# Gate and up products of a feed-forward layer by Strassen's scheme, in a one-layer decoder kernel

**Profile.** One profiled execution on the slowest core, in us unless ns is written; L12 is line 12 of the kernel. 1 busy time (PEld: TensorE's weight loads), 2 busy tenths in 40 slices (PEclk: granted clock), 3 DMA queues, 4 the chain that ended last, 5 costly groups with the idle time before them and its releaser, 6 DMA issues.

```text
span 1587.4 us, 30857 instructions
## 1 busy us (share of the span) xinstructions
PE 1513.2 (95%) x13038; PEld 1409.4 (89%) x13038; DVE 776.5 (49%) x1414; ACT 406.3 (26%) x690; POOL 243.3 (15%) x283
## 2 busy tenths in 40 slices
PE   6999999998999799979989999999999999999995
PEld 6899998997998566558779999999999999999995
DVE  6439887613777446556632332424234242333426
ACT  5322221222222325445542111121111111111112
POOL 4143000005986222200010000000000000000004
PEclk9999999998999889989999999999999999999998
DMA  6122111212332335352212011120111112011122
GB/s 211 61 57 44 40 40 42 55 40 73 93 103 88 103 90 147 121 172 94 94 39 69 27 54 41 54 67 26 55 40 41 49 45 66 28 53 41 40 107 107
DMA packets 115647, 111.79 MB, mean 70 GB/s; under 512 B 15404, under 2 KB 104999, under 8 KB 115496
## 3 DMA queue, kind: packets, MB, share of 16 engines
q1 hardware_dynamic: 88274, 96.54, 19.1%
q10 hardware_dynamic: 24006, 12.12, 2.9%
q0 software_dynamic: 3232, 1.17, 0.6%
HBM read 97.17 MB, written 12.96 MB: 69 GB/s over the span
## 4 chain that ended last, share of the span: by engine, by line
PE 50%; DVE 4%; ACT 2%; issue 1%; DVEq 0%
PE mf_ps L2661 30%; PE mf_ps L2668 15%; PE mf_ps L2621 3%; PE mf_ps L2649 1%; DVE h_lo L2487 1%; ACT h_hi L2384 1%; ACT mo_buf L194 1%; DVE mo_buf L2559 0%; DVE ff_scaled L2531 0%; DVE mo_x L2563 0%; ACT mo_buf L2441 0%; PE mf_ps L2689 0%; DVE ff_acc L2524 0%; PE mf_ps L2631 0%; DVE ff_w_lo L2494 0%
## 5 line engine op out<-in xcount | busy, mean ns | idle before, releaser
L2524 DVE TENSOR_TENSOR ff_acc<-ff_acc,mf_ps 128x344 f32<-128x344 f32 x264 | 135.3, 513 | 184.4 <-PE mf_ps L2668 184.2
L2661 PE MATMUL mf_ps<-h_lo,ff_w_hi 128*128 128x344 f32 x1008 | 213.8, 320 | 0.0
L2661 PE MATMUL mf_ps<-h_hi,ff_w_hi 128*128 128x344 f32 x1008 | 213.6, 320 | 0.0
L2661 PE MATMUL mf_ps<-h_hi,ff_w_lo 128*128 128x344 f32 x1008 | 212.7, 319 | 0.0
L2668 PE MATMUL mf_ps<-ff_h_hi,ff_d_hi 128*128 128x344 f32 x528 | 169.2, 320 | 2.0 <-issue 2.0
L2661 PEld LDWEIGHTS mf_ps<-h_hi,ff_w_lo 128*128 128x128 f32 x1008 | 169.2, 188 | 0.0
L2661 PEld LDWEIGHTS mf_ps<-h_hi,ff_w_hi 128*128 128x128 f32 x1008 | 169.1, 188 | 0.0
L2668 PE MATMUL mf_ps<-ff_h_hi,ff_d_lo 128*128 128x344 f32 x528 | 169.0, 320 | 0.0
L2661 PEld LDWEIGHTS mf_ps<-h_lo,ff_w_hi 128*128 128x128 f32 x1008 | 168.8, 188 | 0.0
L2668 PE MATMUL mf_ps<-ff_h_lo,ff_d_hi 128*128 128x344 f32 x528 | 168.2, 319 | 0.0
L2370 POOL TENSOR_TENSOR ff_x<-ff_x,ff_scaled 128x1024 f32<-128x1024 f32 x7 | 16.4, 2355 | 758.5 <-DVE ff_scaled L2531 758.5
(11 more groups left out here) (441 smaller groups left out, 2389.7 us busy)
## 6 DMA issues: line engine op xcount, KB each, us to landing
fs_keys<-in_cache_k_dram SPq DMA_DIRECT2D x64, 192.0 KB, 2.5
at_values<-in_cache_v_dram SPq DMA_DIRECT2D x64, 192.0 KB, 2.5
ff_raw<-in_w_gate_dram SPq DMA_DIRECT2D x22, 512.0 KB, 3.9
ff_raw<-in_w_up_dram SPq DMA_DIRECT2D x22, 512.0 KB, 4.2
ff_d_raw<-in_w_down_dram SPq DMA_DIRECT2D x22, 512.0 KB, 5.7
in_raw<-in_w_in_dram ACTq DMA_DIRECT2D x20, 512.0 KB, 3.9
ld_x<-in_x_prompt_dram SPq DMA_DIRECT2D x8, 512.0 KB, 4.5
mo_o_raw<-in_w_out_dram SPq DMA_DIRECT2D x8, 512.0 KB, 6.1
```

The source lines that it names most:

```text
L2524: dve.tensor_tensor(part, part, ps[:, b, 0:TG], ALU.add).then_inc(down_added, 1)
L2661: last = pe.matmul(bank(t % 2 * 3 + g)[:, 0:TG], a[:, k], b[:, k, group(g)], start=(k == 0 and n == 0), stop=(k == KD - 1 and n == 2))
```

**Timings so far.**

| | before |
|---|---|
| time, median of 3 runs (lowest to highest) | 1590.44 us (1588.84 to 1595.37) |
| the profiled execution's own time | 1589.25 us |
| its span | 1587.4 us |
| PE (TensorE matmul) busy | 1513.2 us, 95% |
| PEld (TensorE weight load) busy | 1409.4 us, 89% |
| DVE (VectorE) busy | 776.5 us, 49% |
| ACT (ScalarE) busy | 406.3 us, 26% |
| POOL (GpSimd) busy | 243.3 us, 15% |
| granted TensorE clock, mean | 0.977 of full speed |
| DMA | 111.79 MB, mean 70 GB/s |

**Task.**

```python
    mix = jnp.concatenate([y_a, y_b, y_c], axis=-1) @ p['w_out'][l]
    x = x + rmsnorm(mix, p['g_post_mix'][l])
    h = rmsnorm(x, p['g_pre_ffn'][l])
    f = (jax.nn.silu(h @ p['w_gate'][l]) * (h @ p['w_up'][l])) @ p['w_down'][l]
    x = x + rmsnorm(f, p['g_post_ffn'][l])
```

**Modification.**

- The token axis (1032) is split in two halves of 516, the depth (1024) in two halves of 512, and the 22 hidden tiles in two halves of 11. Every tile of gate and up weights is handled together with its partner 11 tiles on: 22 such pairs `u` (11 of gate, 11 of up, in turn). Each is a 2 by 2 block product, done with 7 block products (Winograd's form of Strassen's scheme) in place of 8. A block product is 4 blocks of depth, 3 passes, 2 groups of 258 columns.
- GpSimd forms the four sums of weight blocks; ScalarE and VectorE cut all seven stationary blocks. VectorE adds the results (`second_sum`, `third_sum`, `last_sum`); two products accumulate in PSUM onto earlier ones. GpSimd multiplies three quarters of the silu by the up result.
- The moving operands need sums and differences of token halves, formed once, on GpSimd and VectorE, and cut into high and low parts.
- Hidden values are stored to device memory and loaded again. The down product comes after all gate and up products, as a stage of its own, with its operands loaded per pair of tiles.
- The 8-row sample chunk is mixed first, a full chunk of 128 rows last. After `turn`, one VectorE instruction over all 8 blocks takes the place of 8 on ScalarE and 8 on VectorE.

```diff
+        tasks = [(0, 1), (1, 1), (0, 2), (1, 2)] + [(u, n) for u in range(2) for n in (6, 7, 5, 4, 3)] + [
+            (u, n) for u in range(2, NF) for n in (1, 6, 2, 7, 5, 4, 3)]
+        place = {task: q for q, task in enumerate(tasks)}
+        Q = len(tasks)
+        BANKS = {1: 0, 2: 0, 6: 2, 7: 4, 4: 4, 5: 6, 3: 6}
+        banks_of = lambda u, n: slice(4, 6) if u == 1 and n in (1, 2) else slice(BANKS[n], BANKS[n] + 2)
+        in_ps = lambda u, n: ps[:, banks_of(u, n), 0:TQ]
+        SUM_OF = {5: 0, 6: 1, 7: 2, 4: None, 3: 3, 1: None, 2: None}
+
+        def stationary(u, n):
+            if n == 1:
+                return raw[u % 2][:, 0, low]
+            if n == 2:
+                return raw[u % 2][:, 0, high]
+            if n == 4:
+                return raw[u % 2][:, 1, high]
+            return sums[SUM_OF[n]][:]
 
...
-                sp.wait_ge(multiplied, 4 * pairs)
-                for c in range(tiles):
-                    sp.dma_start(x1[0:rows_of(c), c], m.x1_dram[tokens(c)]).then_inc(x1_in[group_of(c)], 16)
+                sp.wait_ge(h_done, tiles)
+                sp.dma_start(ff_g[:], m.g_post_ffn[0:1, :].to_broadcast([P, D])).then_inc(ff_g_in, 16)
+                for i in range(1, pairs):
+                    load_w(2 * i)
+                    load_w(2 * i + 1)
+                    store_hidden(i - 1)
+                sp.wait_ge(w_lo_cut, place[NF - 2, 3] + 1)
+                load_down(0)
+                sp.wait_ge(multiplied, place[NF - 1, 2] + 1)
+                load_down(1)
+                store_hidden(pairs - 1)
+                for i in range(2, pairs):
+                    sp.wait_ge(down_done, U * (i - 1))
+                    load_down(i)
+                    if i == 3:
+                        for c in range(tiles):
+                            sp.dma_start(x1[0:rows_of(c), c], m.x1_dram[tokens(c)]).then_inc(x1_in[group_of(c)], 16)
...
+                def weight_sums(u, half):
+                    a = raw[u % 2]
+                    if half == 0:
+                        if u > 0:
+                            pool.wait_ge(w_lo_cut, place[u - 1, 3] + 1)
+                        pool.wait_ge(w_in[u % 2], 32 * (u // 2 + 1))
+                        pool.tensor_tensor(sums[0][:], a[:, 1, low], a[:, 1, high], ALU.add).then_inc(sum_ready, 1)
+                        pool.wait_ge(sum_ready, 4 * u + 1)
+                        pool.tensor_tensor(sums[1][:], sums[0][:], a[:, 0, low], ALU.subtract).then_inc(sum_ready, 1)
+                    else:
+                        pool.tensor_tensor(sums[2][:], a[:, 0, low], a[:, 1, low], ALU.subtract).then_inc(sum_ready, 1)
+                        pool.wait_ge(sum_ready, 4 * u + 3)
+                        pool.tensor_tensor(sums[3][:], a[:, 0, high], sums[1][:], ALU.subtract).then_inc(sum_ready, 1)
+
+                pool.wait_ge(h2_done, 7)
...
+                def keep_first(u):
+                    act.wait_ge(multiplied, place[u, 1] + 1)
+                    if u >= 2:
+                        act.wait_ge(u2_done, u - 1)
+                    act.copy(s1[u % 2][:], in_ps(u, 1)).then_inc(s1_done, 1)
...
+                def turn(p):
+                    n = rows_at(p)
+                    dve.wait_ge(turned, p + 1)
+                    dve.tensor_tensor(h2[:, :, tokens_at(p)], columns(turn_banks(p))[:, :, 0:n],
+                                      g2.unsqueeze(2).broadcast_to([P, KD, n]), ALU.mult).then_inc(h2_done, 1)
+
+                def cut_own(p):
+                    c = chunk_at[p]
+                    cols = slice(c * P, min((c + 1) * P, TH))
+                    dve.wait_ge(own_hi_cut, p)
+                    dve.tensor_tensor(own_lo[:, :, cols], h2[:, :, cols], own_hi[:, :, cols].bitcast(F32),
+                                      ALU.subtract).then_inc(own_lo_cut, 1)
...
+                def second_sum(u):
+                    dve.wait_ge(multiplied, place[u, 6] + 1)
+                    dve.wait_ge(s1_done, u + 1)
+                    if u > 0:
+                        dve.wait_ge(c12_done, u)
+                    dve.tensor_tensor(u2[:], s1[u % 2][:], in_ps(u, 6), ALU.add).then_inc(u2_done, 1)
+
+                def third_sum(u):
+                    dve.wait_ge(multiplied, place[u, 7] + 1)
+                    dve.wait_ge(u2_done, u + 1)
+                    if u > 0:
+                        dve.wait_ge(c22_done, u)
+                    dve.tensor_tensor(u3[:], u2[:], in_ps(u, 7), ALU.add).then_inc(u3_done, 1)
...
+                def last_sum(u, n):
+                    i = u // 2
+                    dve.wait_ge(multiplied, place[u, n] + 1)
+                    k = (5, 4, 3).index(n)
+                    f, a = ((1, 1), (1, 0), (0, 1))[k]
+                    if n == 5:
+                        dve.wait_ge(u3_done, u + 1)
+                    if u % 2 == 0:
+                        if i >= 2:
+                            dve.wait_ge(hid_stored[i % 2], 32 * (i // 2))
+                        to = hid[i % 2][:, f, a]
+                    else:
+                        if i > 0:
+                            dve.wait_ge(hidden, 3 * (i - 1) + k + 1)
+                        to = rest[k][:]
+                    dve.tensor_tensor(to, (u3 if n == 5 else u2)[:], in_ps(u, n), ALU.add).then_inc(
+                        (c22_done, c21_done, c12_done)[k], 1)
+
...
-                def gate_up(t):
-                    pe.wait_ge(w_lo_cut, t + 1)
-
-                    pe.wait_ge((gated, hidden)[t % 2], t // 2)
-                    for k in range(KD):
-                        for n, (a, b) in passes(t):
-                            for g in range(NG):
-                                last = pe.matmul(bank(t % 2 * 3 + g)[:, 0:TG], a[:, k], b[:, k, group(g)],
-                                                 start=(k == 0 and n == 0), stop=(k == KD - 1 and n == 2))
...
+                def product(q):
+                    u, n = tasks[q]
+                    pe.wait_ge(w_lo_cut, q + 1)
+                    wait_banks(u, n)
+                    into, (hi, lo) = in_ps(u, n), moving[n]
+                    fresh, final = n in (1, 6, 7, 5), n not in (1, 7, 5)
+                    for k in range(KH):
+                        for i, (a, b) in enumerate(((w_hi, hi), (w_hi, lo), (w_lo, hi))):
+                            for g in range(2):
+                                last = pe.matmul(into[:, g], a[q % 4][:, k], b[:, k, g * TQ:(g + 1) * TQ],
+                                                 start=(fresh and k == 0 and i == 0), stop=(k == KH - 1 and i == 2),
+                                                 skip_group_check=True)
...
+                def down(i, order):
+                    pe.wait_ge(down_lo, 4 * (i + 1))
+                    for k, (n, g) in enumerate(order):
+                        if i * U + k >= 4:
+
+                            pe.wait_ge(down_added, i * U + k - 3)
+                        elif k < 2:
+                            pe.wait_ge(c21_done, NF)
                         else:
-                            pe.wait_ge(lo_done, tiles)
-                        down_unit(u, n, g, 6 + u % 2)
+                            pe.wait_ge(c12_done, NF)
+                        down_unit(i, k, n, g)
...
-                for c in range(tiles):
-                    mix(c)
-                    if c >= 1:
-                        turn(c - 1)
-                for t in range(2):
-                    for g in range(2):
-                        first_units(t, g)
+                for p in range(tiles):
+                    mix(p)
+                    if p >= 1:
+                        turn(p - 1)
+                for q in range(4):
+                    product(q)
                 turn(tiles - 1)
-                for t in range(2):
-                    first_units(t, 2)
-                gate_up(2)
-                gate_up(3)
-                for i in range(1, pairs):
-                    gate_up(4 * i)
-                    down(i - 1)
-                    for t in range(1, 4):
-                        gate_up(4 * i + t)
-                pe.wait_ge(d_lo_cut, 2 * pairs)
-                for u, (n, g) in enumerate(last_units):
-                    pe.wait_ge(hid_lo, NF + g)
-                    pe.wait_ge(down_added, (pairs - 1) * U + max(0, u - 3))
-                    down_unit(u, n, g, (6, 7, 4, 5)[u % 4])
-                    for c in turned_after.get(u, []):
-                        end_turn(c)
+                for q in range(4, Q):
+                    product(q)
+                for i in range(pairs):
+                    down(i, units if i < pairs - 1 else last_units)
```

More of the change, by code:

```diff
@@ new lines, in mix_and_feed @@
+        w_lo = [at(f"ff_w_lo{s}", [P, KH, P], F32R, offset=near + (2 * s + 1) * STAT) for s in range(4)]
+        off = near + 8 * STAT + 8192
+        quarter = [P, 2, TQ]
+        s1 = [at(f"ff_s1_{s}", quarter, F32, offset=off + s * 2080) for s in range(2)]
+        u2 = at("ff_u2", quarter, F32, offset=off + 2 * 2080)
```

(198 more changed lines are left out.)

435 lines of the change are left out of this document (226 added, 209 removed).

**After the run.** Faster: a run takes 2.6% less time than it did.

| | before | after |
|---|---|---|
| time, median (lowest to highest) | 1592.63 us (1588.84 to 1595.37), 4 runs | 1551.74 us (1545.48 to 1554.97), 4 runs |
| ratio, 95% interval | | 0.9736 (0.9715 to 0.9758) |
| the profiled execution's own time | 1589.25 us | 1554.97 us |
| its span | 1587.4 us | 1553.3 us |
| PE busy | 1513.2 us | 1469.1 us |

The kernel is 2.6% faster, 40.9 us by the medians. The two profiled executions differ by less, 34.3 us, because the part ahead of the change, whose code is the same, ended 7.6 us later in the one of after (its stage starts at 694.41 us, that of before at 686.79 us). From the start of the changed stage to the end the traces differ by 41.7 us, which is what the medians say. The forecast started from the 1590.44 us of the first three runs before; a fourth raised their median to 1592.63.

What follows compares the result with a forecast made beforehand. The prediction took TensorE to bound the kernel where the change acts. Its terms, 1590 - 57 + 5 - 5 - 2 + 3, gave about 1535 us, shaded to 1538 us, with 1522 to 1562 at 8 chances in 10.

Steps and rivals of the forecast that it cites:

- the main term: Gate and up matmuls: 499.6 us before, 442 us after, 57 us less.
- TensorE sets the end, so matmul time removed comes off nearly whole: Amid the pairs: TensorE busy 100 us of 100, VectorE only 39.85, so removed matmul time shortens the end nearly whole.
- The price of a matmul of 258 columns, read off a line through 344 and 512 columns: Gate and up products: 120 ns per matmul, above a transposition's 109 ns, so the weight load stays hidden.
- the 93 of the line: Block products cut to 194 columns: 93 ns per matmul if columns set the pace, at 0.430 ns per column.
- The slow rival in the forecast: Gate and up: unhidden weight loads pace matmuls near 157 ns, 580 us, end near 1670 us; slower by over 0.5%: 0.04.
- The start of the block products costs 5 us more: Start of products: TensorE idles some 10 us where about 5 before, awaiting the last full chunk and token-half differences; +5.
- The chunk stage gains 5 us from the shorter turn: Chunk stage: serial turn work of 2.06 and 2.16 us becomes one instruction, back to 12.0 us per chunk; about -5.
- The order of the chunks was counted only as a cost: Start of products: last chunk now a full one, needed by most token-half differences; counted within the +5 us of idling.
- The bubble before the last down product goes (-2): Before the last down product: TensorE's bubble disappears, -2 us.
- Boundaries and late loads in the down stage give back 3 us: Down stage: two boundaries or late loads may give back 3 us.
- Extra work on the other engines has room: In the pairs: extra VectorE, ScalarE and GpSimd work has room, VectorE estimated at under half its time.

**Why the prediction was right, and where it was off.**

The forecast was 1538 us (1522 to 1562), faster; it is 1551.7 us, faster, inside the range, but the gain is 40.9 us where some 55 were summed up (the terms give 56). That it still fell inside the range is thanks to the main term and to the width of the range; nearly every term was off, and all but one towards too large a gain.

- **TensorE sets the end, so matmul time removed comes off nearly whole: right, and the main cause.** Gate and up took 3168 matmuls of 344 columns at 157.7 ns, 499.6 us; they take 3696 of 258 columns at 120.7 ns, 446.2 us: 53.3 us less. With one block product done twice, so that there are eight again, the kernel took 1611.6 us, 59.9 us more than the changed one and 1.3% more than the kernel before, at nearly the same 120.9 ns per matmul. So the whole gain is the block product that is not done, 22 x 24 x 120.9 = 63.8 us. The rest is a price for it: the same columns in narrower matmuls (eight products would be 4224 of them, 510.7 us for 499.6) take 11 us, and the start of the products takes 12 us.
- **The price of a matmul of 258 columns, read off a line through 344 and 512 columns: right in size (120 for 120.7 ns), by a narrow margin.** The prediction took the weight load, one per matmul, to stay hidden because transpositions with their own load cost 109 ns each. With 194 columns a matmul still cost 112.2 ns; with 194 columns and 64 weight columns instead of 128 it cost 91.3 ns, near the 93 of the line. So 128 weight columns have a pace of their own of 112 ns, and the change sits 8.5 ns above it; that the load sets it, and not the width of the matmul, is argued and not shown, since the run halved both. The Trainium skill, page "TensorE: Matmul & The Clock Gate", section "LDWEIGHTS (loading the stationary operand)", prices a load by its columns, P / 1.2 ns; for 128 columns that is 107 ns and for 64 it is 53 ns. These runs agree with the first, with 112.2 ns measured beside the 107. The second they can't show: with 64 weight columns the moving columns set the pace, at 91.3 ns. The slow rival in the forecast, loads that pace the matmuls near 157 ns because each is recorded at 188 ns, did not come: loads overlap one another, and their recorded length is not their spacing.
- **The start of the block products costs 5 us more: mis-sized, it was 12.0 us.** The join, from the first block product to the last wait before they run through, holds the first products and took 43.3 us for 24.1 us of work (19.2 us lost) where before 30.5 us held 23.3 us of work (7.2 us lost). 13.7 of the 19.2 us are waits for VectorE. The prediction counted idle time alone and guessed it at 10 us where it had been 5, so the idle time itself was 3.7 us too low. It left out that TensorE, after the longer waits, ran at the lower clock (granted clock 0.84 on average there, two matmuls every 0.43 us instead of 0.24): that and the ends of the matmuls before the waits cost 5.5 us, where they cost 2.2 us before. With all differences of token halves and their cuts shortened to 2 columns, the stretch from the first output product to the down stage got 10.6 us shorter and the kernel took 1540.4 us, so preparing these operands is what made it longer. With only GpSimd's differences cut short the kernel took 1549.9 us, within the noise of the changed one. That does not clear GpSimd: one cut of its own stayed in that run and held VectorE for 3.94 us in an instruction of 0.69 us, on the path to TensorE's next products. Its share of the 10.6 us, some 3 us by that row, is an estimate and was not tested alone.
- **The chunk stage gains 5 us from the shorter turn: wrong, about 1 us.** From its first to its last matmul (and the transposition behind it) it took 110.1 us before and 109.2 us after, and nine output products and eight transpositions are 107 us. It was bound by TensorE at 12.0 us per chunk all along. The 13 us rhythm in the chain of waits was that of the norm chain, which ran behind TensorE; what it cost was paid once, at the join (5.0 us of waits there before), not per chunk.
- **The order of the chunks was counted only as a cost, since the last chunk is now a full one: wrong in sign.** With the order put back alone the kernel took 1557.3 us, 5.6 us more.
- **The bubble before the last down product goes (-2): wrong.** TensorE now waits 2.3 us once, at the start of the down stage, for the last cut of the hidden values on VectorE; before it idled 2.0 us.
- **Boundaries and late loads in the down stage give back 3 us: 1.2 us by the pace (158.05 for 157.2 ns), and at times more.** In five of the six altered kernels' traces the wait at the start of the down stage was followed by a spell at the lower clock (granted clock 0.84 to 0.91 over the next 15 to 18 us), and the first 1500 down matmuls took 238.7 to 239.5 us instead of 237.1; the trace of the changed kernel has none. Passing the hidden values through memory, 23 MB more of traffic, left nothing else to be seen on the path there.
- **Extra work on the other engines has room: right.** VectorE is busy 50.65 of 100 us amid the products, a little over the half that was estimated, and none of it is waited for there.

**What to carry to other kernels.**

Where TensorE is busy all the time, a scheme that trades a product for additions on idle engines pays the full time of the matmuls it saves, minus what the narrower matmuls add (11 us here) and what its preparation costs at the join (12 us here), where nothing else fills TensorE; size that join as a chain of its own, and allow for the lower clock after its waits (here after those of 2.1, 3.2 and 6.3 us, not after those of 0.7 and 1.4 us). Helper engines are part of that chain: look at whose instructions grow beside GpSimd's before work is moved there. Before splitting products into narrower ones, find what the weight columns alone allow: here 258 columns over 128 weight columns still paid by the column (120.7 ns), and 194 did not (112.2 ns). A rhythm in the chain of waits that is longer than TensorE's own work per step does not show that TensorE lost that time; its first and last matmul do.

**What the runs showed of the hardware that was not expected.**

- A float32r matmul of 194 columns with its own load of 128 weight columns took 112.2 ns, and with a load of 64 weight columns 91.3 ns, both at a granted clock of 1.00. With the 128, a quarter fewer moving columns than 258 had saved only 8.5 ns. The loads are recorded at 192 ns each in the first and 135 ns in the second.
- While GpSimd ran an instruction on SBUF tensors, VectorE's instructions with two SBUF inputs stood still until it was done, or nearly so: 128x1 ones took 1.74 and 2.02 us instead of 0.16 us beside GpSimd instructions of 2.35 and 2.36 us, and a subtraction over 1520 columns took 4.09 us instead of 1.74 us beside one of 3.47 us. Amid the products the subtraction over 512 columns took 875 ns on average where it takes 0.69 us undisturbed. The Trainium skill, page "GPSIMD Engine Reference", section "Key points", names this: GpSimd shares its SBUF interfaces with VectorE, in contention with instructions that have two SBUF inputs. The traces agree. Amid the products it cost TensorE nothing, since those instructions had slack there; at the join, where VectorE is the path, they had none.
